# Strassen products for ten tile pairs, branch blocks as pieces, and two gate blocks from raw fp32 units

## The chip, the cores and the metric

The kernel runs on 8 cores of one Trainium2 chip, one program for all. The metric is the device time of the slowest core in microseconds. Cores don't talk to each other: each gets the tokens up to the end of its own block, and stores 128 rows of the result.

## The reference

One layer (DEPTH = 1) over 1024 tokens of width 1024, float32. Each core needs the projections for x and B of the state space branch over all earlier tokens (it recomputes the state), and all else for its own 128 tokens.

```
u = layer_norm(x) * (1 + scale) + shift
z, xbc, dt_raw, sc_b, sc_c, sc_x, sc_g = split(u @ w_in)
xbc = silu(causal_depthwise_conv(xbc, conv_ssm_w, conv_ssm_b))
y = ssd_chunked_scan(xh * dt, dt * a_head, bm, cm) + d_skip * xh
y = grouped_rms(y * silu(z)) * ssm_norm_w ;  y_a = y @ w_branch_a
v = causal_depthwise_conv(sc_c * sc_x, conv_sc_w)
y_b = (silu(sc_g) * sc_b * v) @ w_branch_b
g_a, g_b = split(sigmoid(u @ w_gate + b_gate))
mixed = (g_a * y_a + g_b * y_b) @ w_out
out = layer_norm(DN_ALPHA * x + gate * mixed, ln_g, ln_b)
```

## The kernel before

**Precision.** A product that must be exact enough is made of three float32r matmuls (`three`, L1089 to L1091): high x high, high x low, low x high part. ScalarE casts a raw unit of weights (128 x 1024) to its high part (`split_hi`, L504); GpSimd subtracts that from the raw unit and so makes the low part (`split_lo`, L677, four pieces of 256 columns; one unit by VectorE, L801). Window projections C, SCC, SCX (L1239) and the units of w_branch_b and w_out (WB, WO; L1114, L1256) are multiplied as raw fp32.

**Opening.** x is normalised, transposed (L1140), scaled and shifted into `uf` (L520), and split into `u2`, high and low. While the eight k tiles of u come, PE multiplies each with tiles 0 and 1 ("first", L1150, L1157). VectorE sums w_mod against c there (L782). Then the dt projection (L1196), 32 matmuls.

**Tiles.** 24 conv tiles of 128 output channels over 1024 tokens, three per group of heads (B, X, X), each into the PSUM pair i % 2: `P` is its first 512 tokens, `Q` its last 512, 8 k x 3 matmuls each. Then the tap on ScalarE (L566), three conv taps on VectorE (L884) that read the pair bank, silu (L576), and transposes T (L1229), which ScalarE (L602) or VectorE (L911) reads.

**Order.** `schedule()` writes one list of jobs, and each engine walks the same list, so every engine has the same order. Between tiles stand the jobs of the own tokens: Z, SG, SB, GT blocks (four units of 1024, 24 matmuls into one bank of `ows`), windows, WA (w_branch_a, two per group), and per group A, state, y, yT. `gate_mods` spreads the nine steps of the adaLN gate (L792 to L797) over groups 1 to 5. The tail after the last tile: GT 0, the last group, WB, the mix of branches (L1017, L1021), mT, WO, and the last layer norm.

**Rings.** `raw` has 3 places, `w_hi` and `w_lo` 5 each, windows 3 of their own; in the tail 8 more raw places. SyncE issues every load in the order of the units (`load_unit`, L417), and waits for the low part of the unit that had the place before.

Of the kernel before, what the change touches and what calls it, by code (L numbers as in the profile page):

```python
# [69 lines left out]
RAW, RING = 3, 5  # L70
TAIL_RAW = 8
TAIL_EARLY = 4
AHEAD = RING - 1
CV = 2
# [4 lines left out]
LO_COLS = HALF // LO_PARTS


def schedule():

    own = {
# [7 lines left out]
    }  # L92
    gate_mods = {5: (0,), 7: (1,), 8: (2,), 10: (3,), 11: (4,), 13: (5,), 14: (6,), 16: (7,), 17: (8,)}
    between = {16: [("qT", 0)], 19: [("gate", 0)], 22: [("qT", 1)]}
    jobs = [("first", 0), ("lo", ("P", 2, 0)), ("tap", 0), ("tap", 1),
# [3 lines left out]
    for i in range(3, 3 * GROUPS - 1):  # L99
        g, r = divmod(i, 3)  # L100
        jobs += [("P", i)] + (between.get(i, []) if r else [("A", g - 1)]) + [("Q", i), ("T", i - 1), ("tap", i)]
        jobs += own[i][0] + [("conv", i)] + own[i][1]
        jobs += [("mod", m) for m in gate_mods.get(i, ())] + [(("state", "y", "yT")[r], g - 1)]
        jobs += [("rms", g - 1)] if r == 2 else []

    i, g = 3 * GROUPS - 1, GROUPS - 1
    jobs += [("rms", g - 1), ("P", i), ("yT", g - 1), ("Q", i), ("tap", i), ("hi", ("WA", 2 * g - 1, 0)), ("conv", i),
             ("T", i - 1), ("WA", 2 * g - 2), ("GT", 0), ("T", i), ("WA", 2 * g - 1), ("A", g),
             ("state", g), ("WB", 0), ("y", g), ("WB", 1), ("yT", g), ("rms", g), ("WB", 2), ("WA", 2 * g), ("mix", 0),
             ("WB", 3), ("mT", 0), ("WA", 2 * g + 1), ("mix", 1), ("WO", 0), ("mT", 1), ("WO", 2), ("WO", 1), ("WO", 3)]  # L110
# [4 lines left out]
N_UNITS = {"first": 2, "P": 1, "Z": 4, "SG": 4, "SB": 4, "GT": 4,
           "WB": 2, "WA": 1, "WO": 2}
WHOLE = ("WB", "WO")
N_TFILLS = {"dt": 2, "dtT": 1, "decay": 1, "T": 2, "A": 1, "state": 1, "y": 1, "yT": 1, "qT": 1, "mT": 1, "gate": 2}
N_OFILLS = {"C": 1, "SCC": 1, "SCX": 1, "Z": 1, "SG": 1, "SB": 1, "GT": 1, "WB": 1, "WA": 1, "WO": 1}


def numbered():

    unit, tfill, ofill = {}, {}, {}
    n = t = o = 0
    for job in schedule():
        unit[job], tfill[job], ofill[job] = n, t, o
        n += N_UNITS.get(job[0], 0)
        t += N_TFILLS.get(job[0], 0)
        if job[0] in ("WB", "WO") and job[1] % 2:  # L130
            ofill[job] = ofill[(job[0], job[1] - 1)]
        else:
            o += N_OFILLS.get(job[0], 0)
    return unit, tfill, ofill, n
# [1283 lines left out]
```

## Time and profile before

| | us |
|---|---|
| median of 3 runs | 544.91 |
| lowest | 543.45 |
| span of the profiled execution, core 6, the slowest | 542.6 |
| spans of the eight cores in it | 539.7 to 542.6 |

The span is what the profile shows of one execution. A page lists busy time per engine, then the span in slices, DMA, the chain that ended last, and groups of instructions. PE is TensorE, DVE VectorE, ACT ScalarE, POOL GpSimd, SP SyncE.

### The profile page before, as it was taken

Reading aid. Unit: us, or ns where it says so; the run is one execution under the profiler, and the core shown is the slowest. Engines: PE = TensorE matmul, PEld = TensorE weight load, DVE = VectorE, ACT = ScalarE, POOL = GpSimd, SP = SyncE. Lnnn points to the kernel's source line nnn. Section 1 sums busy time; section 2 is a strip of 40 time slices with the busy share of each in tenths; the row PEclk is TensorE's granted clock in tenths of the full one; section 3 lists DMA queues with packets and bytes.
Section 4 is the critical chain, followed back from the end, with each engine's and each line's share of the span. In section 5 each row is a group of like instructions: output and inputs, shape, how many; then the busy total and the mean of one; then the engine's idle time right before and its main releaser. Section 6 shows DMA issues by size and latency. Waiting matters only on the chain.

```text
span 542.6 us, 6992 instructions; the slowest of 8 cores (539.7 to 542.6 us)
## 1 busy us (share of the span) xinstructions
PE 513.3 (95%) x2568; PEld 423.1 (78%) x2568; DVE 261.1 (48%) x403; ACT 231.6 (43%) x309; POOL 298.0 (55%) x427
## 2 busy tenths in 40 slices
...
GB/s 229 330 331 277 100 113 156 156 194 161 34 163 225 156 120 81 274 188 97 228 197 77 43 228 181 75 108 146 95 156 40 149 111 148 98 116 228 336 289 39
DMA packets 26341, 87.79 MB, mean 162 GB/s; under 512 B 2882, under 2 KB 3138, under 8 KB 26308
## 3 DMA queue, kind: packets, MB, share of 16 engines
...
HBM read 86.81 MB, written 0.52 MB: 161 GB/s over the span
## 4 chain that ended last, share of the span: by engine, by line
PE 92%; DMA 4%; SPq 1%; DVE 1%; ACT 0%; issue 0%; DVEq 0%; ACTq 0%
PE pair L1089 15%; PE pair L1091 15%; PE pair L1090 15%; PE ows L1239 8%; PE ows L1089 5%; PE ows L1091 5%; PE ows L1090 5%; PE tbs L1294 4%; DMA w_sc<-w_mod 4%; PE tbs L1229 4%; PE ows L1114 3%; PE pair L1150 3%; PE pair L1157 1%; PE ows L1256 1%; PE tbs L1302 1%; PE tbs L1140 1%
## 5 line engine op out<-in xcount | busy, mean ns | idle before, releaser
L677 POOL TENSOR_TENSOR w_lo<-raw,w_hi 128x256 fp32r<-128x256 f32 x344 | 250.8, 767 | 181.8 <-ACT w_hi L504 181.7
L1089 PE MATMUL pair<-u,w_hi 128*128 128x512 f32 x352 | 139.8, 397 | 0.0
L1091 PE MATMUL pair<-u,w_lo 128*128 128x512 f32 x352 | 137.3, 390 | 0.0
L1090 PE MATMUL pair<-u,w_hi 128*128 128x512 f32 x352 | 137.2, 390 | 0.0
L884 DVE SCALAR_TENSOR_TENSOR cv<-pair,par,cv 128x1023 f32<-128x1023 f32 (+2 forms) x72 | 92.0, 1279 | 25.7 <-ACT cv L566 24.0
L504 ACT CAST w_hi<-raw 128x1024 fp32r<-128x1024 f32 x87 | 88.3, 1044 | 30.8 <-DMA raw<-w_units 30.4
L1091 PEld LDWEIGHTS pair<-u,w_lo 128*128 128x128 f32 x352 | 66.1, 188 | 14.0
L1089 PEld LDWEIGHTS pair<-u,w_hi 128*128 128x128 f32 x352 | 66.1, 188 | 13.4 <-issue 0.2
L1090 PEld LDWEIGHTS pair<-u,w_hi 128*128 128x128 f32 x352 | 66.2, 188 | 13.2 <-issue 0.2
L911 DVE TENSOR_TENSOR xw<-tbs,wdec 128x512 f32<-128x512 f32 x32 | 20.6, 686 | 92.0 <-PE tbs L1229 92.0
L576 ACT ACTIVATE cv<-cv 128x1024 f32<-128x1024 f32 x23 | 24.3, 1060 | 81.9 <-DVE cv L884 81.8
L566 ACT ACTIVATE cv<-pair,par 128x1024 f32<-128x1024 f32 x24 | 29.0, 1212 | 69.7 <-PE pair L1091 67.2
L1239 PE MATMUL ows<-u_win,w_win 128*128 128x132 f32 x384 | 46.5, 276 | 0.0
L1239 PEld LDWEIGHTS ows<-u_win,w_win 128*128 128x128 f32 x384 | 45.2, 190 | 0.5
L1089 PE MATMUL ows<-w_hi,u 128*128 128x512 f32 x96 | 38.4, 400 | 0.0
L1091 PE MATMUL ows<-w_hi,u 128*128 128x512 f32 x96 | 37.5, 391 | 0.0
L1090 PE MATMUL ows<-w_lo,u 128*128 128x512 f32 x96 | 37.4, 390 | 0.0
L1005 DVE SCALAR_TENSOR_TENSOR ya<-ows,y_rstd,ya 128x512 f32<-128x512 f32 x12 | 9.0, 746 | 48.9 <-PE ows L1091 48.9
L602 ACT COPY bt<-tbs 128x512 f32<-128x512 f32 (+1 forms) x16 | 7.7, 535 | 46.6 <-PE tbs L1229 46.6
L1294 PE MATMUL tbs<-xw,bt 128*128 128x256 f32 x112 | 25.5, 379 | 0.0
L1229 PEld LDWEIGHTS tbs<-ident,cv 128*128 128x128 f32 x184 | 21.5, 141 | 3.1
L1229 PE MATMUL tbs<-ident,cv 128*128 128x128 f32 x184 | 24.0, 272 | 0.0
...
## 6 DMA issues: line engine op xcount, KB each, us to landing
raw<-w_units SPq DMA_DIRECT2D x92, 512.0 KB, 4.3
w_win<-w_windows SPq DMA_DIRECT2D x24, 512.0 KB, 6.1
w_sc<-w_mod SPq DMA_DIRECT2D x16, 512.0 KB, 20.8
raw_tail<-w_units SPq DMA_DIRECT2D x12, 512.0 KB, 10.5
xt<-x SPq DMA_DIRECT2D x8, 512.0 KB, 11.3
wm<-w_mod_gate SPq DMA_DIRECT2D x8, 512.0 KB, 4.6
...
x_own<-x SPq DMA_DIRECT2D x1, 512.0 KB, 9.9
```

Source lines behind the costliest of these rows:

```text
L504: a_.copy(hi_unit(n), raw_unit(n)).then_inc(hi_done, 1)
L566: a_.activation(cv[:, i % CV, :], pair[i % 2][:], ACT.Identity, bias=par[:, CONV_B + ct:CONV_B + ct + 1], scale=par[:, 4 * ct + 3:4 * ct + ...
L576: a_.activation(cv[:, i % CV, :], cv[:, i % CV, :], ACT.Silu).then_inc(silu_s, 1)
L677: last = g_.tensor_tensor(lo_unit(n)[:, j, cs], raw_unit(n)[:, j, cs], hi_unit(n)[:, j, cs], ALU.subtract)
L884: v.scalar_tensor_tensor(out=tile[:, k:SEQ], in0=pair[i % 2][:, 0:SEQ - k], scalar=par[:, c4 + 3 - k:c4 + 4 - k], in1=tile[:, k:SEQ], op0= ...
L911: ins = v.tensor_tensor(xw[:, 4 * k:4 * k + 4, cols].rearrange("p c (h d) -> p c h d", h=2), bank[:].rearrange("p (c h d) -> p c h d", c=4 ...
L1089: mm(bank, s_hi, m_hi, start=start, stop=False)
L1090: mm(bank, s_hi, m_lo, start=False, stop=False)
L1091: return mm(bank, s_lo, m_hi, start=False, stop=stop)
L1229: last = tr(bank[:, P * c:P * (c + 1)], cv[:, i % CV, HALF * h + P * c:HALF * h + P * (c + 1)], ident[:])
L1239: last = mm(bank[:, 0:WIN], w_win[:, w % WIN_RING, P * k:P * (k + 1)], u_win[:, k, :], start=k == 0, stop=k == KT - 1)
L1294: mm(bank[:, 0:GW], bt[:, c, :], xw[:, c, :], start=c == 0, stop=c == CH - 2)
```

## The change

**Products.** Tiles are taken in pairs, p = 0 to 11. Pair 0 is streamed with u as before, with the dt products in the same stage (`dt_part`). Pair 1 is multiplied plainly (N, four quarters of 24 matmuls). Pairs 2 to 11 are 2 x 2 block products: two tiles of weights, two halves of K, two halves of the tokens. Seven products (M:p.1 to M:p.7) of 4 k tiles x 3 matmuls of 512 columns stand for the eight. VectorE makes four sums of weights per pair in place in `raw_pair` (`add_weights`), ScalarE copies product 1 to `snap`, and VectorE combines the products in seven steps (c11, s6, u4, c12, u3, c22, c21) in SBUF and in the PSUM pairs. Once, four more operands of u (2, 3, 5, 6; four k tiles each) are made: 16 sums (US), 16 casts (U), 16 low parts (UL). A pair's raw weights have one place each (`raw_pair`), reloaded for the next pair after the last low part.

**Pieces.** All split weights are pieces of 512 columns in a ring of ten (14 in the tail). Branch blocks (Z, SG, SB, GT, WA) put only the high part there; the low part is written over the raw unit. Windows and blocks share three raw places (`raw_own`; 8 more in the tail).

**Gates.** GT:0 and GT:2 stay split; gate blocks 1 and 3 are GR, raw fp32 units against the fp32 `u_win`. All four gate blocks and all gate steps (mod) now stand in the tail.

**Orders.** Each engine has a written list of its own. The places around pair 5 and the tail of each:

```diff
+PE_ORDER = order("""
+first:0 SCC:0 SCX:0 dtT:0 N:0 C:0 N:1 T:0 SCC:1 N:2 SCX:1 decay:0 N:3 C:1 Z:0.0 T:1 M:2.1 T:2 Z:0.1 M:2.2 A:0 Z:0.2
+M:2.6 Z:0.3 M:2.5 state:0 SCC:2 M:2.3 T:3 M:2.7 SCX:2 M:2.4 y:0 SG:0.0 yT:0 M:3.1 T:4 WA:0 M:3.2 A:1 WA:1 M:3.6 C:2
...
+M:4.3 T:7 WA:3 M:4.7 Z:1.1 M:4.4 SCC:4 Z:1.2 M:5.1 T:8 M:5.2 A:2 Z:1.3 M:5.6 state:2 M:5.5 C:3 M:5.3 T:9 y:2 M:5.7 SCX:4
+SB:0.0 M:5.4 yT:2 M:6.1 T:10 WA:4 M:6.2 A:3 WA:5 M:6.6 C:4 M:6.5 M:6.3 T:11 M:6.7 state:3 SB:0.1 M:6.4 y:3 SB:0.2 SB:0.3
...
+y:6 M:11.7 C:7 SB:1.0 M:11.4 qT:0 SB:1.1 T:22 WB:0 SB:1.2 yT:6 SB:1.3 GT:0.0 WA:12 T:23 GT:0.1 WA:13 qT:1 WB:2 GT:0.2
+A:7 WB:1 GT:0.3 state:7 GT:2.0 GT:2.1 GT:2.2 y:7 WB:3 GT:2.3 GR:1.0 yT:7 GR:1.1 GR:1.2 GR:1.3 GR:3.0 WA:14 GR:3.1 gate:0
+GR:3.2 mT:0 GR:3.3 WA:15 WO:0 mT:1 WO:2 WO:1 WO:3
+""")
+DVE_ORDER = order("""
+conv:0.1 conv:0.2 conv:0.3 conv:1.1 SCX:0 conv:1.2 dt:0 conv:1.3 UL:0.3 C:0 UL:1.3 sum:2.1 US:0.2 US:1.2 US:2.2 US:3.2
+dt:1 dt:2 dt:3 US:0.5 dt:4 SCX:1 conv:2.1 lo:9 conv:2.2 dt:5 conv:2.3 decay:0 US:1.5 lo:12 UL:2.3 US:2.5 T:1 UL:3.3
+UL:0.5 US:3.5 sum:2.2 UL:1.5 T:2 UL:2.5 lo:15 UL:3.5 conv:3.1 lo:18 conv:3.2 C:1 conv:3.3 sum:2.3 c11:2 s6:2 UL:0.2
...
+sum:5.2 conv:9.1 sum:5.3 conv:9.2 T:8 conv:9.3 c11:5 sum:5.4 s6:5 lo:68 state:2 u4:5 C:3 sum:6.1 c12:5 y:2 conv:10.1
+u3:5 conv:10.2 SCX:4 conv:10.3 lo:72 sum:6.2 yT:2 c22:5 lo:75 T:10 WA:4 c21:5 sum:6.3 sum:6.4 conv:11.1 WA:5 conv:11.2
+c11:6 conv:11.3 s6:6 lo:81 C:4 u4:6 lo:84 c12:6 T:11 lo:86 conv:12.1 u3:6 conv:12.2 sum:7.1 state:3 conv:12.3 sum:7.2
...
+state:7 lo:185 WB:0 mod:6 y:7 GT:2.3 WB:1 yT:7 mod:7 GR:1.3 mod:8 WB:2 mix:0 GR:3.3 WB:3 mix:1 WO:1 WO:3
+""")
+SP_ORDER = order("""
...
+raw:74 raw:75 mod:2 xown:0 raw:76 late:0 raw:77 mod:3 raw:78 raw:79 mod:4 raw:80 raw:81 raw:82 raw:83 raw:84 mod:5
+raw:85 raw:86 mod:6 raw:87 raw:88 raw:89 raw:90 bias:2 mod:7 raw:91 raw:92 raw:93 mod:8 raw:94 raw:95 raw:96 bias:3
+""")
```

The product job on TensorE, what it waits for, the raw gate block, the weight sums, and the first and last steps of the combination:

```diff
+                elif kind == "M":
+                    p, m = i
+                    op, (of, half) = PRODUCTS[m][1], PRODUCT_BANK[m]
+                    wait_lo(pe, n)
+                    if m == 1:
+                        pe.wait_ge(conv_s, 3 * (2 * p - 1))
+                    elif m == 6:
+                        pe.wait_ge(snap_s, p - 1)
+                    elif m == 3:
+                        pe.wait_ge(str_s, steps(p, 2))
+                    elif m == 5:
+                        pe.wait_ge(conv_s, 3 * 2 * p)
+                    elif m == 4:
+                        pe.wait_ge(str_s, steps(p, 5))
+                    if p == 2 and op in (2, 3, 5, 6):
+                        wait_u_sum_lo(pe, op)
+                    for k in range(4):
+                        f = slice(P * k, P * (k + 1))
+                        last = three(pair[of][:, HALF * half:HALF * (half + 1)], part_of(n, 0)[:, f], part_of(n, 1)[:, f],
+                                     u7[k][:, op, 0, :], u7[k][:, op, 1, :], k == 0, k == 3)
+                    last.then_inc(used, 1)
...
+                elif kind == "GR":
+
+                    dst = bank(job) if i[1] else o_bank(job)
+                    pe.wait_ge(raw_in[raw_place[r]], 16 * raw_loads(r))
+                    for k in (2 * i[1], 2 * i[1] + 1):
+                        last = mm(dst[:], u_win[:, k, HALO:WIN], raw_unit(r)[:, HALF * (k % 2):HALF * (k % 2 + 1)], start=k == 0, stop=k == KT - 1)
+                    last.then_inc(whole_used, 1)
...
+                dst, first, second, op = {1: ((1, 0), (1, 0), (1, 1), ALU.add), 2: ((0, 0), (1, 0), (0, 0), ALU.subtract),
+                                          3: ((0, 1), (0, 1), (0, 0), ALU.subtract),
+                                          4: ((1, 0), (1, 1), (0, 0), ALU.subtract)}[step]
...
+                elif kind == "c11":
+
+                    dve.wait_ge(snap_s, i - 1)
+                    wait_used(dve, ("M", (i, 2)))
+                    v.tensor_tensor(pair[0][:, 0:HALF], pair[0][:, 0:HALF], snap[:, 0, :], ALU.add).then_inc(str_s, 1)
...
+                elif kind == "c21":
+
+                    wait_used(dve, ("M", (i, 4)))
+                    v.tensor_tensor(pair[1][:, 0:HALF], snap[:, 1, :], pair[1][:, 0:HALF], ALU.subtract).then_inc(str_s, 1)
```

Splits, tap and the gate rows:

```diff
             def split_lo(n):
-                pool.wait_ge(hi_done, split_count(n))
-                for j in range(2):
-                    for h in range(LO_PARTS):
-                        cs = slice(LO_COLS * h, LO_COLS * (h + 1))
-                        last = g_.tensor_tensor(lo_unit(n)[:, j, cs], raw_unit(n)[:, j, cs], hi_unit(n)[:, j, cs],
-                                                ALU.subtract)
+                pool.wait_ge(hi_done, n + 1)
+                for h in range(LO_PARTS):
+                    cs = slice(LO_COLS * h, LO_COLS * (h + 1))
+                    last = g_.tensor_tensor(part_of(n, 1)[:, cs], raw_block(n)[:, cs], part_of(n, 0)[:, cs], ALU.subtract)
                 last.then_inc(lo_pool, 1)
...
+                    if p == 0:
+                        wait_used(act, ("first", 0))
+                        act.wait_ge(mod_ready, 2 * KT)
+                    elif p == 1:
+                        wait_used(act, ("N", i))
+                    else:
+                        act.wait_ge(str_s, steps(p, 7 if i % 2 else 4))
...
             def load_gate_mod(m):
                 if m >= MOD_RING:
                     sp.wait_ge(gate_s, m - MOD_RING + 1)
+                else:
+                    wait_used(sp, ("M", (LAST, 6)))
```

## Rows read from the trace of the kernel before

**Rows 1.** The page: span, busy time of each engine, bytes moved in forty slices.
```profile
span 542.6 us, 6992 instructions; the slowest of 8 cores (539.7 to 542.6 us)
...
PE 513.3 (95%) x2568; PEld 423.1 (78%) x2568; DVE 261.1 (48%) x403; ACT 231.6 (43%) x309; POOL 298.0 (55%) x427
...
GB/s 229 330 331 277 100 113 156 156 194 161 34 163 225 156 120 81 274 188 97 228 197 77 43 228 181 75 108 146 95 156 40 149 111 148 98 116 228 336 289 39
```

**Rows 2.** Windows: stretch, length, each engine's busy us, clock, DMA share, GB/s.
```profile
34.00:60.00 26.00, 25.96 (x131) 21.87 (x132) 23.29 (x33) 18.54 (x35) 13.79 (x28) 1.00 0.82 260
...
244.30:298.50 54.20, 54.20 (x283) 46.17 (x282) 24.96 (x37) 21.63 (x28) 30.00 (x41) 1.00 0.48 149
...
34.00:535.70 501.70, 501.58 (x2536) 416.09 (x2536) 236.23 (x357) 217.99 (x293) 285.67 (x400) 1.00 0.50 154
```

**Rows 3.** Waits of TensorE: us in total, times, longest.
```profile
PE tbs L1140 <- ACT xt L508: 12.5, 2, 10.7
...
PE ows L1164 <- DMA c_row<-rows: 7.5, 1, 7.5
...
PE pair L1150 <- ACT u L525: 2.1, 1, 2.1
```

**Rows 4.** Chain of waits in order of time: start us, us, what.
```profile
43.19 1.83 PE pair L1150 x8
...
45.02 0.91 PE pair L1157 x4
...
45.93 0.87 PE tbs L1140 x8
...
106.37 1.80 PE ows L1239 x16
...
113.66 3.02 PE tbs L1294 x14
...
502.89 3.44 PE ows L1114 x8
```

**Rows 5.** VectorE with SBUF operands: lines' min/median/max ns, timeline, one group.
```profile
L820 DVE TENSOR_TENSOR u<-uf,u x9: 689/1099/1228, 32.4 to 57.0; 128x512 fp32r<-128x512 f32 x9
...
L968 DVE TENSOR_TENSOR e_s<-e_s,cbm x8: 691/736/867, 117.6 to 503.6; 128x512 f32<-128x512 f32 x8
...
48.55 1.44 POOL L721 TENSOR_TENSOR u<-uf,u 128x256 fp32r<-128x256 f32 x2
...
49.36 1.18 DVE L820 TENSOR_TENSOR u<-uf,u 128x512 fp32r<-128x512 f32 x1
...
L782 DVE CUSTOM_DVE_ANT_0 w_sc<-w_sc,ows,par 128x1024 f32<-128x1024 f32 x8 | 10.2, 1272 | 2.0 <-DMA w_sc<-w_mod 1.9
```

**Rows 6.** Groups by form: out<-in, shapes, count, busy us, mean ns, idle before.
```profile
L677 POOL TENSOR_TENSOR w_lo<-raw,w_hi 128x256 fp32r<-128x256 f32 x344 | 250.8, 767 | 181.8 <-ACT w_hi L504 181.7
...
L504 ACT CAST w_hi<-raw 128x1024 fp32r<-128x1024 f32 x87 | 88.3, 1044 | 30.8 <-DMA raw<-w_units 30.4 <-PE ows L1091 0.5
...
L525 ACT CAST u<-uf 128x512 fp32r<-128x512 f32 x16 | 9.1, 619 | 0.0
...
L566 ACT ACTIVATE cv<-pair,par 128x1024 f32<-128x1024 f32 x24 | 29.0, 1212 | 69.7 <-PE pair L1091 67.2 <-PE pair L1157 2.4
...
L884 DVE SCALAR_TENSOR_TENSOR cv<-pair,par,cv 128x1023 f32<-128x1023 f32 x24 | 30.6, 1276 | 24.0 <-ACT cv L566 24.0
...
L576 ACT ACTIVATE cv<-cv 128x1024 f32<-128x1024 f32 x23 | 24.3, 1060 | 81.9 <-DVE cv L884 81.8
...
L957 DVE TENSOR_TENSOR tz<-ows,bg_row 128x512 f32<-128x512 f32 x3 | 2.1, 688 | 1.0 <-PE ows L1091 1.0
```

**Rows 7.** Waits of SyncE's queue, and DMA issues with KB and us to landing.
```profile
SPq L417 <- POOL w_lo L677: 351.7, 77, 21.2
...
raw<-w_units SPq DMA_DIRECT2D x92, 512.0 KB, 4.3
...
w_win<-w_windows SPq DMA_DIRECT2D x24, 512.0 KB, 6.1
```

More of the change, by code:

```diff
@@ L68 @@
 N_ROWS = R_C + D
[L70 to L74, printed above, removed]
+PIECES = 10
+TAIL_PIECES = 4
+RAWS = 3
+TAIL_RAWS = 8
+PAIRS = 12
 X_BY_SCALAR = 5
 MOD_RING = 2
-WIN_RING = 3
 LO_PARTS = 2
 LO_COLS = HALF // LO_PARTS
-def schedule():
-    own = {
[7 rows of a table removed]
[L92 to L95, printed above, removed]
[3 rows of a table removed]
[L99 to L110, printed above, removed]
-    return jobs
@@ L114 @@
-WINDOWS = ("C", "SCC", "SCX")
[L115 to L119, printed above, removed]
-def numbered():
[L124 to L134, printed above, removed]
+K_ORDER = (0, 4, 1, 5, 2, 6, 3, 7)
@@ new lines @@
+""")
[3 more added lines that the diff above has]
+UL:0.5 US:3.5 sum:2.2 UL:1.5 T:2 UL:2.5 lo:15 UL:3.5 conv:3.1 lo:18 conv:3.2 C:1 conv:3.3 sum:2.3 c11:2 s6:2 UL:0.2
+sum:2.4 UL:1.2 UL:2.2 UL:3.2 state:0 u4:2 lo:24 c12:2 sum:3.1 u3:2 conv:4.1 SCX:2 conv:4.2 lo:27 y:0 conv:4.3 yT:0
+sum:3.2 c22:2 lo:30 c21:2 T:4 WA:0 conv:5.1 sum:3.3 conv:5.2 WA:1 conv:5.3 c11:3 s6:3 sum:3.4 C:2 lo:36 u4:3 lo:39 c12:3
@@ new lines @@
+c22:6 y:3 c21:6 SB:0.3 sum:7.3 conv:13.1 c11:7 conv:13.2 lo:94 conv:13.3 yT:3 s6:7 sum:7.4 lo:97 u4:7 WA:6 c12:7 T:13
+conv:14.1 WA:7 conv:14.2 u3:7 conv:14.3 sum:8.1 c22:7 c21:7 SCX:5 sum:8.2 conv:15.1 sum:8.3 T:14 conv:15.2 c11:8
+conv:15.3 sum:8.4 s6:8 lo:113 state:4 u4:8 C:5 sum:9.1 c12:8 y:4 conv:16.1 u3:8 conv:16.2 lo:117 conv:16.3 sum:9.2 c22:8
+c21:8 sum:9.3 yT:4 lo:120 T:16 WA:8 conv:17.1 sum:9.4 conv:17.2 c11:9 WA:9 conv:17.3 lo:126 s6:9 SCX:6 u4:9 lo:129 c12:9
+T:17 lo:131 conv:18.1 u3:9 conv:18.2 sum:10.1 state:5 conv:18.3 sum:10.2 c22:9 y:5 c21:9 sum:10.3 conv:19.1 c11:10
@@ new lines @@
+conv:19.2 C:6 conv:19.3 yT:5 lo:139 s6:10 sum:10.4 lo:142 u4:10 WA:10 c12:10 T:19 conv:20.1 WA:11 conv:20.2 u3:10
+conv:20.3 sum:11.1 c22:10 c21:10 sum:11.2 conv:21.1 sum:11.3 conv:21.2 T:20 conv:21.3 c11:11 sum:11.4 s6:11 state:6
+u4:11 SCX:7 c12:11 y:6 conv:22.1 u3:11 conv:22.2 mod:0 conv:22.3 c22:11 C:7 qT:0 c21:11 T:22 mod:1 conv:23.1 mod:2
+conv:23.2 yT:6 conv:23.3 lo:171 WA:12 SB:1.3 T:23 lo:175 mod:3 qT:1 WA:13 lo:177 mod:4 lo:181 lo:183 GT:0.3 mod:5
+state:7 lo:185 WB:0 mod:6 y:7 GT:2.3 WB:1 yT:7 mod:7 GR:1.3 mod:8 WB:2 mix:0 GR:3.3 WB:3 mix:1 WO:1 WO:3
@@ new lines @@
+""")
+WINDOWS = ("C", "SCC", "SCX")
+BLOCKS = ("Z", "SG", "SB", "GT")
+WHOLE = ("WB", "WO", "GR")
+GATES = ("GT", "GR")
+N_SLOTS = {"first": 4, "N": 1, "M": 1, "Z": 2, "WA": 2, "SG": 2, "SB": 2, "GT": 2}
+N_RAWS = {"C": 1, "SCC": 1, "SCX": 1, "Z": 1, "WA": 1, "SG": 1, "SB": 1, "GT": 1, "GR": 1, "WB": 2, "WO": 2}
+N_TFILLS = {"dtT": 1, "decay": 1, "T": 2, "A": 1, "state": 1, "y": 1, "yT": 1, "qT": 1, "mT": 1, "gate": 2}
+GT_BANKS = (2, 5, 1, 0)
+O_BANKS = {("SCC", 0): 1, ("C", 0): 1, ("WB", 0): 3, ("WB", 1): 3, ("WB", 2): 4, ("WB", 3): 4, ("WA", 14): 5, ("WA", 15): 2,
+           ("WO", 0): 0, ("WO", 1): 0, ("WO", 2): 1, ("WO", 3): 1}
@@ L137, in tile_kind, with ring @@
+def ring(n_all, n_tail, size, extra, extra_first):
+    own = [(n_tail + k) % size for k in range(size)]
+    more = [size + k for k in range(extra)]
+    tail = more + own if extra_first else own + more
+    place = [n % size if n < n_tail else tail[(n - n_tail) % len(tail)] for n in range(n_all)]
+    before = [max([m for m in range(n) if place[m] == place[n]], default=None) for n in range(n_all)]
+    return place, before
 def tile_kind(i):
```

1265 lines of the change are left out of this document (746 added, 519 removed), and 10 rows, old and new, of tables (jobs, own).

## Prediction

> **What bounds the kernel now.** I read the page's totals first [rows 1]: TensorE (PE) is busy 95% of the span, every other engine 43 to 55%. The windows [rows 2] say where the missing 5% lies: before 34 us, while DMA brings x and w_mod, and after 535.7 us, in the last normalisation. Between them PE is busy 501.6 of 501.7 us at a granted clock of 1.00, the higher of its levels. The waits of PE [rows 3] agree: three, all in the opening. So from 34 us the time is the number of matmuls times their spacing. Spacing comes from the chain of waits [rows 4], not from the "mean ns" of the groups, because overlapping matmuls read 390 ns each there: eight float32r matmuls of 512 columns take 1.83 us, 0.229 each; eight records of raw fp32 matmuls of 512 columns 3.44 us, 0.43 each, two records per matmul, so 0.86. A window projection takes 1.80, eight transposes 0.87, a state 3.2.
>
> **What leaves PE.** A tile pair was 2 x 48 float32r matmuls; seven products of 4 x 3 are 84. Ten pairs save 120 x 0.229 = 27.5 us. Pair 1 (N) and pair 0 (first) keep their counts. A gate block of 24 float32r matmuls, 5.5 us, becomes 8 raw fp32 ones, 16 records x 0.43 = 6.9 us; two blocks add 2.8. The dt products move into the streaming stage: 32 x 0.229 = 7.3 us leave the gap after it and return inside it, because there PE is already full [rows 2]; a k step takes 1.83 + 0.91 + 0.87 = 3.6 us on PE [rows 4] and would take 4.5, against 2 x 1.28 + 0.16 + about 1.1 = 3.8 on VectorE (DVE) [rows 5]. So zero. PE work: -27.5 + 2.8 = -24.7 us, and 542.6 - 24.7 = 517.9 if PE never waits. Moves and splits cost nothing on PE itself.
>
> **What the others gain, per three pairs in the middle**, M:5.1 to M:8.1. PE does there 252 products at 0.229 = 57.7 us, two branch blocks 11.0, four WA 5.5, six windows 10.8, two states 6.9, six T 5.1, and y, A and yT 3.8: 101 us. Weight slots of 512 columns number 45; eight of their low parts are on VectorE, 37 on GpSimd (POOL) at 2 x 0.77 [rows 6], with masks and roots some 62 us, 61%, near the 57% of before [rows 2]. ScalarE (ACT) goes from 1.04 per 1024 columns to 0.62 per 512 [rows 6]: 45 x 0.62, six taps of 1.21, six silus of 1.06 [rows 6], three snapshots of 0.59, tables and small copies, some 57 us. Both have room. DVE: 18 conv taps 23.0; 21 combinations of products, each with one PSUM operand, at 0.69 [rows 6] 14.5; T, WA, C, SCX, state, y, yT, SB 24; and 12 weight sums and 8 low parts with both operands in SBUF. The price of such an SBUF pair lies between 0.69 and 1.23, the ends of the u subtraction [rows 5]. I take 0.8, near the 0.74 median of e_s [rows 5], because POOL's duty is unchanged there; 20 x 0.8 = 16. Sum 77 us of 101: no bound by amount, but 77% where it was 46% [rows 2], and in one fixed order.
>
> The row at 49.36 us shows why the price varies [rows 5]: POOL ran a subtraction from 48.55 to 49.99, and DVE's started inside it and took 1.18 instead of 0.69. The Trainium skill (SBUF — State Buffer, section "SBUF: two separate sides") makes this an exclusive lock, the later one blocked until the other's instruction ends; by it DVE would have ended at 49.99 + 0.69 = 50.68, and it ended at 50.54, so the trace nearly agrees. That rule speaks against this change, which gives DVE about 94 such operations.
>
> **Where PE waits anew.** The order is laid beside PE's by hand, each operation from its row.
> (a) Opening. SCC:0 needs the bank freed by the second copy of dt, 2 x 0.57 after the stream: 1.2 us. N:0 needs tap 0 and three conv taps, 1.21 + 3 x 1.28 after that; two windows and dtT cover all but 0.9. decay waits 0.6 for the dt chain.
> (b) Operand wave. M2.6 waits for the fourth low part of operand 5 (UL:3.5 on DVE). Before it DVE has 9 conv taps 11.5, SCX, C, decay and T 9.2, dt some 8, and 21 SBUF pairs 16.8: 46 us after the first tap at about 69.5, and some 4 us of its own waits: 119.5. PE reaches it at 117.5. Wait 2; each 0.1 us on the SBUF price moves it by 2. POOL, which makes operand 6 after each step of operand 5, and ACT with its 16 casts run beside this and are needed only by M2.4.
> (c) Then M2.5 needs tile 3's conv: three taps 3.84, a low part 0.8, C 1.46 = 6.1, against M2.6 and Z0.3, 4.1. Wait 2. At M3.1 tile 4's conv is behind SCX and y: 1.5.
> Sum of the opening: 8.
> (d) Middle. Two loops per pair, here for pair 5. First: M5.3 -> c12 0.69 -> tap 10 1.21 -> three taps 3.84 -> M6.1, with y (1.8, after PE's), u3 0.69 and SCX 1.35 between them in DVE's queue: 10.0 us, while PE has T, y, M5.7, SCX, a quarter block, M5.4 and yT, 11.1. Second: M5.4 -> c21 -> tap 11 -> three taps -> M6.5. Ahead of c21 in the queue stand a low part, a sum, yT, c22, a low part, T:10 and WA:4 (0.3 to 0.8 each operation), the last two waiting for PE: c21 ends 6.7 us after M5.4. Then two sums, taps 1, WA:5 (PE gives it at 9.8), tap 2, c11, tap 3: 13.8, and PE's own work there is 14.4. So the loops close with 1.1 and 0.6 us left. A third loop is the ring of three raw places, now shared by windows and blocks: from the end of WA:3 to Z:1.2 PE has M4.7, Z1.1, M4.4 and SCC, 8.7 us; reload, cast and subtraction take 4.3 [rows 7] + 0.62 + 1.53, and for the second half 0.62 to 1.53 more: 7 to 8. This pattern occurs three times. I put 2 us on the whole middle; the lower end is nothing, the upper 2 us for each of nine pairs, were all margins overdrawn.
> (e) Tail. Modulation of the gate moves here (nine operations on DVE, eight of them 1024 columns wide, about as long as a conv tap). T:23 waits 0.8 for tile 23's silu, mT:1 0.7 for the last mix, after tanh and WB:3. The loads: 28 units and six rows of w_mod_gate, 18 MB, in about 50 us, 356 GB/s, where the trace never moved more than 339 in a slice [rows 1]; eleven places ahead (20 us of PE) absorb that. I put 2. If the places are filled late it is 5.
> Sum of waits: 8 + 2 + 2 = 12. Span 517.9 + 12 = 529.9. The runs' median, 544.91, stands 2.3 above this execution's span, so 532.2; I say 532.0.
>
> SP's loads now stand in one written list. A gate row (mod) waits there for DVE's step two before, and every raw unit behind it waits too, for which ACT, POOL and in the end PE wait; that is why the upper end of (e) is 5. Before, SP waited 352 us on POOL [rows 7], and PE for none of it [rows 3].
>
> **Rivals.**
> 1. Forecast: PE remains the bound, waits 8 to 17 us, 528 to 537. Chance 0.50.
> 2. The planned order holds everywhere, waits at most 5: 517.9 + 2.3 + 0 to 5, 520 to 525. For: the covers in (d) close by my rows. Against: (b) and (c) don't. 0.12.
> 3. The two DVE loops run late. Each SBUF pair at 1.1 instead of 0.8 puts 5 x 0.3 = 1.5 into the second loop, 0.9 of it uncovered, 9 x 0.9 = 8, and 21 x 0.3 = 6 into (b): waits 12 + 14 = 26, so 546; at 0.95 it is 12 + 1.4 + 3 = 16.4, so 537. For: u's subtraction had 1.10 as its median [rows 5]. 0.18, centred on 541.
> 4. Loads late: the raw ring misses 1.5 us three times and three more by windows landing in 6.1 [rows 7], and the tail 5 to 8 behind the mod rows: waits 12 + 4.5 + 4.5 + 4: 545, or 540 by half. 0.11.
> 5. The other side: slower than before. One mechanism, DVE in the second loop: every SBUF pair blocked for a whole POOL instruction, 0.69 + 0.72 = 1.41 [rows 5]. Then five in a loop add 3.1, 2.5 uncovered, and 21 in the wave add 13: waits 9 x 2.5 + 13 + 12 = 48, so 568. It decides from 24.7 us of waits on, where 21 x + 9 (5 x - 0.6) = 12.7, x = 0.27, a price of 1.07. For it: half of u's subtractions took 1.1 or more [rows 5]; against: e_s, deep in the middle, never passed 0.87. 0.09. The lock of the Trainium skill's page "SBUF — State Buffer" would give this case.
>
> **How the numbers follow.** A measurement tells about 2% from no change: 534.0 and 555.8. Faster: all of rival 2, 0.7 of the forecast, a little of 3 and 4: 0.12 + 0.35 + 0.04 = 0.51. Slower by over 2%: 0.05 of rival 5 and 0.02 of 3, 0.07. Within: 0.42. The range, 521 to 549, leaves out 0.03 of rival 2 below and above it rival 5 and the ends of 3 and 4, 0.16.
>
> **What would show it.** The three matmul lines into the pair banks fall from 352 records to 280 for M and 32 for N, still spaced 0.229 in the chain; the raw gate blocks show 32 records at 0.43. PE's busy time from the stream's begin to the last matmul is 24 to 25 us lower. The waits of PE name DVE once or twice near M2.6 and M2.5, 2 us each; if they name DVE's conv or its combinations at every pair, rival 3 holds, and the mean of the sums and low parts tells it from rival 5. Waits on raw, or on casts that waited for raw, are rival 4. The prediction is wrong if PE's work falls by another amount, or if PE waits less than 5 or more than 17 us in all.

## The result and the profile after

| | us |
|---|---|
| kernel after, four runs | 548.90, 550.43, 560.84, 567.55; median 555.63 |
| kernel before, beside it | 544.88 median |
| ratio | 1.010, interval 1.0074 to 1.0125 |
| span of the profiled execution after, core 4, the slowest | 548.7 |
| spans of its eight cores | 539.7 to 548.7 (before: 539.7 to 542.6) |

The forecast was 532.0, with a range up to 549. The change made the kernel 1% slower. Two of these four runs, one of the four of before, four of the five of e2 below and all of e3 had a lower TensorE clock on some cores over a long stretch, and every ratio here leaves such runs out.

The page after, for comparison with [rows 1]:

```profile
span 548.7 us, 7248 instructions; the slowest of 8 cores (539.7 to 548.7 us)
...
PE 501.7 (91%) x2432; PEld 398.8 (73%) x2432; DVE 387.2 (71%) x567; ACT 265.9 (48%) x439; POOL 326.5 (60%) x403
...
PEclk9999999999989999999999999999999999999898
DMA  8996333132414345543333453244335399999951
GB/s 230 330 336 198 116 115 116 39 116 82 149 50 147 110 116 156 153 119 110 99 94 116 155 177 93 76 133 136 89 106 191 91 300 289 301 339 285 282 221 38
```

PE has 136 records less, as it should: 120 and 48 float32r matmuls gone, 32 raw records come. Yet its busy time fell by 12 us and the span rose. The DMA row stands at 9 over six slices in the tail.

The waits of PE on core 4 (us in total, times, longest), against [rows 3]:

```profile
PE pair L1463 <- ACT u L771: 5.1, 1, 5.1
PE pair L1417 <- POOL lo_more L935: 3.1, 2, 2.1
PE pair L1417 <- issue: 1.8, 1, 1.8
PE ows L1417 <- DVE lo_own L1081: 1.6, 1, 1.6
PE pair L1417 <- DVE cv L1174: 1.4, 2, 0.8
PE pair L1463 <- POOL w_parts L935: 1.2, 1, 1.2
...
PE ows L1597 <- ACT dt_raw L810: 1.1, 1, 1.1
PE tbs L1668 <- ACT bt L858: 1.0, 3, 0.3
```

The 1.1 is SCC:0 (forecast 1.2), the 1.6 and 1.8 stand before M:2.6 and M:2.5 (2 and 2), the two cv waits, 0.6 and 0.8, before N:0 (0.9) and M:3.1 (1.5). So the waits that the prediction placed after the stage are there, near its sizes. The 1.2 for y_g, just ahead of M:3.1, was not in it. New is what stands before the stage (L1463) and in the tail (lo_more).

Windows of core 4, with the columns of [rows 2]:

```profile
155.50:159.00 3.50, 3.49 (x9) 2.79 (x10) 3.00 (x6) 1.57 (x2) 1.70 (x3) 0.52 0.09 33
182.60:283.00 100.40, 100.05 (x511) 84.08 (x511) 72.99 (x110) 51.23 (x85) 64.07 (x83) 1.00 0.43 121
283.00:383.60 100.60, 100.25 (x512) 84.04 (x511) 72.65 (x107) 51.16 (x84) 64.89 (x82) 1.00 0.40 121
460.60:541.70 81.10, 75.78 (x271) 46.90 (x268) 47.32 (x68) 25.20 (x44) 32.91 (x40) 0.98 0.85 265
```

Three pairs in the middle take 100.4 where 101 was reckoned, and PE idles 0.35 there: VectorE's two loops close at 73% duty. In the tail PE idles 5.3 of 81.1.

**Two marks for every kernel.** The 24 first taps (ScalarE, one per tile) say when tile 0 and tile 23 are multiplied; the last WO matmul says when PE ends. A stretch is counted from start to start. Core 4 of after, and before's core 6:

```profile
L825 ACT ACTIVATE cv<-pair,par x24: 1198/1209/1232, 72.2 to 465.4; 128x1024 f32<-128x1024 f32 x24
...
L1624 PE MATMUL tbs<-raw_more,m_f x16: 379/379/379, 538.1 to 541.3; 128*128 128x256 f32 x16
```

```profile
L566 ACT ACTIVATE cv<-pair,par x24: 1196/1209/1227, 60.4 to 489.3; 128x1024 f32<-128x1024 f32 x24
```

The first tap of before, with the 7.3 us of dt products that the stage now holds, would be 67.7 on that core and 66.4 as a mean over the cores (first tap 59.1). After has 72.2, and 72.7 as a mean: 6.3 late. From tap 23 to the last matmul it takes 75.9 on core 4 and 73.1 on core 7.

**The slowest core.** The view of the cores of after:

```profile
core 0: 546.4 us, clock 0.987
...
core 4: 548.7 us, clock 0.990
...
core 7: 539.7 us, clock 0.998
```

The mean clock differs where it did not before. Core 4 in order of time, PE alone, shows why (start us, us, what, and the idle before):

```profile
154.31 0.41 PE L1677 MATMUL tbs<-ident,y_g 128*128 128x128 f32 x2 [1.19 <-DVE y_g L1317]
155.51 0.77 PE L1417 MATMUL pair<-u,w_parts 128*128 128x512 f32 x1 [0.78 <-DVE cv L1174]
156.07 0.63 PE L1418 MATMUL pair<-u,w_parts 128*128 128x512 f32 x1
156.50 0.63 PE L1419 MATMUL pair<-u,w_parts 128*128 128x512 f32 x1
...
158.98 0.39 PE L1419 MATMUL pair<-u,w_parts 128*128 128x512 f32 x1
159.22 0.39 PE L1417 MATMUL pair<-u,w_parts 128*128 128x512 f32 x1
```

After two waits close together the clock stands at the lower level, 1.2 GHz: starts come 0.43 apart instead of 0.23 for eight matmuls, 1.6 us lost. It happens again at 517, behind the two waits for lo_more (1.0 and 2.1). Seven of the eight cores show such a drop ahead of PE's end, between 30 and 39, at 127, 155, 498, 511 or 517 us; core 7 shows none. In before no core has one. The three longest cores, 0, 4 and 6, have two each, the others one or none. The waits alone don't decide it: all eight cores wait 1.6 us at M:2.6, and only cores 1, 5 and 6 have the drop at 127. There it costs little, because the wait of 1.8 at M:2.5 is then gone.

### The profile page after: what moved, and what is told of

The parts are those of the page before. It is cut to its first block, busy times and chain, and to the rows that moved or that the text cites. A ratio compares the mean times of both kernels' runs of the same rounds, so it can differ in the third digit from the quotient of the medians.

```text
span 548.7 us, 7248 instructions; the slowest of 8 cores (539.7 to 548.7 us)
## 1 busy us (share of the span) xinstructions
PE 501.7 (91%) x2432; PEld 398.8 (73%) x2432; DVE 387.2 (71%) x567; ACT 265.9 (48%) x439; POOL 326.5 (60%) x403
## 4 chain that ended last, share of the span: by engine, by line
PE 79%; DVE 7%; DMA 7%; POOL 4%; issue 2%; ACT 1%; SPq 0%; DVEq 0%; ACTq 0%
PE pair L1417 13%; PE pair L1419 13%; PE pair L1418 13%; PE ows L1597 7%; DMA raw_more<-w_units 5%; PE tbs L1662 4%; PE ows L1417 4%; PE ows L1418 3%; PE ows L1419 3%; PE tbs L1587 3%; PE pair L1463 3%; DMA xt<-x 2%; POOL w_parts L935 2%; DVE cv L1174 1%; PE pair L1480 1%
## 5 line engine op out<-in xcount | busy, mean ns | idle before, releaser
L935 POOL TENSOR_TENSOR w_parts<-raw_pair,w_parts 128x256 fp32r<-128x256 f32 x156 | 127.0, 837 | 55.7 <-ACT w_parts L753 55.6
L935 POOL TENSOR_TENSOR lo_own<-raw_own,w_parts 128x256 fp32r<-128x256 f32 x112 | 92.2, 848 | 71.5 <-ACT w_parts L753 71.4
L1417 PE MATMUL pair<-u,w_parts 128*128 128x512 f32 x312 | 127.1, 407 | 3.5 <-issue 1.8
L1419 PE MATMUL pair<-u,w_parts 128*128 128x512 f32 x312 | 123.6, 396 | 0.0
L1418 PE MATMUL pair<-u,w_parts 128*128 128x512 f32 x312 | 123.6, 396 | 0.0
L1417 PEld LDWEIGHTS pair<-u,w_parts 128*128 128x128 f32 x312 | 59.1, 189 | 17.6 <-issue 3.9
L753 ACT CAST w_parts<-raw_own 128x512 fp32r<-128x512 f32 x84 | 48.6, 623 | 43.9 <-DMA raw_own<-w_units 36.6
L1419 PEld LDWEIGHTS pair<-u,w_parts 128*128 128x128 f32 x312 | 59.1, 189 | 14.0
L1418 PEld LDWEIGHTS pair<-u,w_parts 128*128 128x128 f32 x312 | 59.2, 190 | 12.2
L753 ACT CAST w_parts<-raw_pair 128x512 fp32r<-128x512 f32 x78 | 47.5, 621 | 23.8 <-PE ows L1419 9.2
L1597 PEld LDWEIGHTS ows<-u_win,raw_own 128*128 128x128 f32 x384 | 46.2, 190 | 3.1 <-ACT dt_raw L810 1.6
L1597 PE MATMUL ows<-u_win,raw_own 128*128 128x132 f32 x384 | 47.0, 276 | 1.1 <-ACT dt_raw L810 1.1
L1076 DVE TENSOR_TENSOR raw_pair<-raw_pair 128x512 f32<-128x512 f32 x40 | 33.6, 839 | 11.6 <-DMA raw_pair<-w_tiles 7.3
L935 POOL TENSOR_TENSOR lo_more<-raw_more,w_parts 128x256 fp32r<-128x256 f32 x32 | 26.3, 855 | 15.3 <-ACT w_parts L753 15.3
## 6 DMA issues: line engine op xcount, KB each, us to landing
raw_more<-w_units SPq DMA_DIRECT2D x30, 512.0 KB, 14.3
uf<-w_mod SPq DMA_DIRECT2D x16, 512.0 KB, 19.1
xt<-x SPq DMA_DIRECT2D x8, 512.0 KB, 10.6
```

Of the source, the lines that this page charges most:

```text
L753: a_.copy(part_of(n, 0), raw_block(n)).then_inc(hi_done, 1)
L935: last = g_.tensor_tensor(part_of(n, 1)[:, cs], raw_block(n)[:, cs], part_of(n, 0)[:, cs], ALU.subtract)
L1076: v.tensor_tensor(raw_pair[:, dst[0], dst[1], :], raw_pair[:, first[0], first[1], :], raw_pair[:, second[0], second[1], :], op).then_inc(s ...
L1417: mm(dst, s_hi, m_hi, start=start, stop=False)
L1418: mm(dst, s_hi, m_lo, start=False, stop=False)
L1419: return mm(dst, s_lo, m_hi, start=False, stop=stop)
```

## The experiments

All ratios are to the kernel before on the same chip; e5 to e8 ran on another chip than the other experiments.

| run | ratio | interval |
|---|---|---|
| after | 1.0100 | 1.0074 to 1.0125 |
| e1_dt_behind | 0.9957 | 0.9939 to 0.9974 |
| e2_late_last | one run, 542.46 beside 543.96 | |
| e3_few_load | no ratio | |
| e4_combo | 0.9919 | 0.9897 to 0.9941 |
| e5_aligned | 1.0017 | 1.0004 to 1.0031 |
| e6_before_pad | 1.0135 | 1.0120 to 1.0150 |
| e7_combo_dt | 0.9868 | 0.9851 to 0.9884 |
| e8_combo_all | 0.9801 | 0.9786 to 0.9815 |
| e9_sums_sbuf | 0.9924 | 0.9902 to 0.9946 |
| e10_wdt_early | 0.9843 | 0.9798 to 0.9889 |
| e11_x_own_early | 0.9911 | 0.9877 to 0.9944 |
| e12_before_pad64 | 1.0128 | 1.0108 to 1.0148 |

### The opening: e1, e9, e10

e1 takes the dt products out of the stage again, with what came with them:

```diff
-            act.wait_ge(c_bank_s, 1)
-            for h in range(2):
-                hs = slice(HALF * h, HALF * (h + 1))
-                a_.copy(c_b[:, hs], ows[:, hs]).then_inc(c_copied, 1)
...
-                    v.tensor_tensor_reduce(out=w_sc(kt, a), in0=w_sc(kt, a), in1=c_b[:], scale=1.0, scalar=start,
+                    v.tensor_tensor_reduce(out=w_sc(kt, a), in0=w_sc(kt, a), in1=ows[:], scale=1.0, scalar=start,
...
-first:0 SCC:0 SCX:0 dtT:0 N:0 C:0 N:1 T:0
+first:0 N:0 SCC:0 SCX:0 dtT:0 C:0 N:1 T:0
```

> The changed kernel with its opening put back: the dt products stand behind the streaming stage again as one block, the sums against c read the broadcast row from PSUM, and GpSimd splits unit 3 before it makes the low part of w_dt; TensorE takes N:0 before SCC:0, and the order lists of ScalarE and VectorE have their dt steps after the first taps. Same PE work. Theory A (the late start is the cost: the first full-speed k step begins at 38.0 us instead of 34.0 because two broadcast copies, the w_dt split and sums of 1.74 instead of 1.27 us stand ahead of it): the stage begins within 1 us of 34, the 7.3 us of dt products come out of it and stand behind it, and cover the wait for the first bank; 3.5 to 5 us faster than the changed kernel, ratio to before about 1.002. Theory B (the chain only moves: the wave of operand sums on VectorE, which is busy without a gap from 102 to 125 us, decides when M:2.6 begins): the start is earlier, M:2.6 still begins within 1 us of 125, and the time changes by less than 1 us.

1.4% faster than after, 7.8 us, more than theory A asked for. The first tap comes at 58.9 as a mean, as in before (59.1). Theory B falls: M:2.6 moved with it, from 124.3 to 117.4 as a mean. e1 has several edits in one; e9 and e10 put one each back into the fastest kernel (e8, below).

> The fastest kernel so far (combined, dt steps first, u_win and bt placed behind xt) with one part of the opening put back as in the changed kernel: ScalarE copies the broadcast row c to SBUF ahead of the normalisation, and VectorE's 16 sums read it there instead of PSUM. Theory A (the sums are the cost of the late start, 1.74 us instead of 1.27 each because both operands and GpSimd's splits share SBUF): the first tap comes 3 to 4 us later than at 58.4, the time rises by as much. Theory B (the dt products and the w_dt split inside the stage are the cost): less than 1 us.

> The same fastest kernel with the other part put back: the split of w_dt stands ahead of the u tiles on ScalarE and ahead of unit 3 on GpSimd. Theory A (sums in SBUF are the cost): less than 0.5 us. Theory B (the split stands in the way of unit 3): the first tap 2 to 3 us later. The rest of the 6.3 us of the opening, if neither has it, belongs to the dt products inside the stage.

e9 puts the lines struck out of e1's first diff back. e10, which also moves the cast of w_dt on ScalarE ahead of the u tiles:

```diff
             split_lo(2)
-            split_lo(3)
-            for k in range(1, KT):
-                u_mask(k)
-                u_lo(k - 1)
             pool.wait_ge(wdt_hi_s, 1)
             g_.tensor_tensor(wdt[:, :, HEADS:2 * HEADS], wdt_raw[:], wdt[:, :, 0:HEADS], ALU.subtract).then_inc(wdt_lo_s, 1)
+            split_lo(3)
+            for k in range(1, KT):
+                u_mask(k)
+                u_lo(k - 1)
```

e9 costs 1.2%, 6.7 us, and its first tap comes at 65.3 as a mean against 58.4: the whole delay of the opening, and twice what was expected. e9 also has ScalarE's two copies of c, but on its slowest core they end at 11.85, and the normalisation behind them waits for its statistics until 14.43, so they are not the delay. In e10 the first tap is at 58.6, so the w_dt split has no part in it; its ratio lies 0.4% higher, within its interval. And as e9 alone has the whole 6.3 to 6.9, the dt products inside the stage cost nothing, as was forecast.

How the sums do it stands in the groups. VectorE's sums, after and e1 (busy us, mean ns):

```profile
L1045 DVE CUSTOM_DVE_ANT_0 uf<-uf,c_b,b_scale 128x1024 f32<-128x1024 f32 x8 | 11.5, 1433 | 0.0
L1045 DVE CUSTOM_DVE_ANT_0 uf<-uf,c_b,par 128x1024 f32<-128x1024 f32 x8 | 11.4, 1421 | 0.1
```

```profile
L1041 DVE CUSTOM_DVE_ANT_0 uf<-uf,ows,b_scale 128x1024 f32<-128x1024 f32 x8 | 10.2, 1273 | 0.5 <-DMA uf<-w_mod 0.4
L1041 DVE CUSTOM_DVE_ANT_0 uf<-uf,ows,par 128x1024 f32<-128x1024 f32 x8 | 10.1, 1268 | 0.0
```

GpSimd's groups in the opening, first before, then after:

```profile
L677 POOL TENSOR_TENSOR w_lo<-raw,w_hi 128x256 fp32r<-128x256 f32 x8 | 6.0, 782 | 0.0
L714 POOL TENSOR_TENSOR uf<-uf,par 128x16 f32<-128x16 f32 x16 | 3.5, 217 | 13.0 <-ACT uf L520 13.0
```

```profile
L972 POOL TENSOR_TENSOR uf<-uf,par 128x16 f32<-128x16 f32 x16 | 12.4, 787 | 6.9 <-ACT uf L767 6.9
L935 POOL TENSOR_TENSOR w_parts<-raw_pair,w_parts 128x256 fp32r<-128x256 f32 x8 | 10.9, 1391 | 0.0
```

VectorE itself loses little, 0.16 us a sum. GpSimd loses the rest: a mask of 16 columns goes from 217 to 787 ns, a split from 782 to 1391. Each mask and each u low part stands in the chain from u to PE. With c in PSUM the sum has one SBUF operand, and GpSimd runs at its own pace: e8 and e9, which differ in this edit alone, have 216 and 838 ns a mask. The Trainium skill (SBUF — State Buffer, section "SBUF: two separate sides") names an instruction of VectorE with two SBUF inputs, against one of GpSimd that reads SBUF, as a case for its exclusive lock. Core 4 of after agrees: two sums of VectorE run from 40.14 to 42.62, and two masks of 16 columns take 2.45 us beside them, where e8's take 0.43 (start us, us):

```profile
40.14 1.27 DVE L1045 CUSTOM_DVE_ANT_0 uf<-uf,c_b,par 128x1024 f32<-128x1024 f32 x1
...
41.34 1.28 DVE L1045 CUSTOM_DVE_ANT_0 uf<-uf,c_b,b_scale 128x1024 f32<-128x1024 f32 x1
...
40.24 2.45 POOL L972 TENSOR_TENSOR uf<-uf,par 128x16 f32<-128x16 f32 x2 [0.57 <-ACT uf L767]
```

### The tail: e2, e3, e11

```diff
-raw:74 raw:75 mod:2 xown:0 raw:76 late:0 raw:77 mod:3 raw:78 raw:79 mod:4
+raw:74 raw:75 mod:2 raw:76 raw:77 mod:3 raw:78 raw:79 mod:4
...
-raw:97 raw:98 raw:99 raw:100 raw:101 raw:102 raw:103
+raw:97 raw:98 raw:99 raw:100 raw:101 raw:102 raw:103 xown:0 late:0
```

> The changed kernel with the loads of x_own and of the two broadcast rows of the last norm (1.5 MB, read only in the last 10 us) moved from 460 to 464 us to the end of SyncE's list. Theory A (tail bound by its loads: 8.5 us of waits, DMA share 0.96 or more from 440 to 517 us at about 300 GB/s): 1.5 MB less ahead of the raw units is 5 us at 300 GB/s, of which the tail gives back 2 to 5. Theory B (the tail waits for the order of steps on VectorE, GpSimd and ScalarE, not for bytes): within 0.5 us of the changed kernel.

e3 keeps the order and leaves bytes out: six gate rows and 16 units of the tail are loaded with 64 of their 1024 columns, so its output is not the layer's.

```diff
-                    sp.dma_start(wm[m % MOD_RING][:], w_mod_gate[m]).then_inc(mod_in[m % MOD_RING], 16)
+                    mc = slice(0, D if m < MOD_RING else 64)
+                    sp.dma_start(wm[m % MOD_RING][:, mc], w_mod_gate[m][:, mc]).then_inc(mod_in[m % MOD_RING], 16)
...
+                cols = slice(0, 64) if r >= raw_tail_0 and before is not None and raws[before][0][0] in WHOLE + WINDOWS else slice(0, 2 * HALF)
+                sp.dma_start(raw_unit(r)[:, cols], w_units[r][:, cols]).then_inc(raw_in[raw_place[r]], 16)
```

> Leaves work out: in the tail, rows 2 to 7 of w_mod_gate and 16 of the 39 raw units are loaded with 64 of their 1024 columns only, so that their products use what the place held before. Every DMA, wait and instruction is still there, about 10 MB of the 24 MB of the tail are not. Theory A (bytes bound the tail): the waits for raw_more and w_mod_gate go, 460 to 548 us gets 6 to 8.5 us shorter, 541 to 543 us in all. Theory B (steps bound it): less than 2 us.

The tail can be read by itself; in both profiles all cores have the clock at 1.00 there. From tap 23 to the last matmul every core of e3 takes 69.5 or 69.6; e2's cores take 69.5 to 70.3, after's 71.8 to 75.9. Core 6 of e3:

```profile
L1626 PE MATMUL tbs<-raw_more,m_f x16: 379/379/379, 529.6 to 532.9; 128*128 128x256 f32 x16
```

So 69.5 is the floor set by work, and the tail of after stands above it by 2.3 to 6.4 us, 4.2 as a mean (6 to 8.5 were expected). e3 keeps every wait, so bytes are what holds it. e2 gives nearly all of it back, with 1.5 MB out of the way. But the moved jobs also had SyncE wait for PE and VectorE, 1.1 and 0.9 us on core 4 of after, and e2 moves these waits with the bytes: how the two share is not shown. The chain of after names the place (start us, us, what):

```profile
462.46 10.39 DMA raw_more<-w_units
...
495.90 14.91 DMA raw_more<-w_units
510.84 0.63 ACT w_parts_tail L753
511.54 4.55 POOL lo_more L935 x4
```

The DMA issues of after, then of e8, where x_own comes last (KB each, median us to landing); e2 has 10.5, as before had for its tail units:

```profile
raw_more<-w_units SPq DMA_DIRECT2D x30, 512.0 KB, 14.3
```

```profile
raw_more<-w_units SPq DMA_DIRECT2D x30, 512.0 KB, 10.6
```

> The same fastest kernel with the loads of x_own and the two rows of the last norm back where the changed kernel has them, in the middle of the tail's loads. Theory A (tail bound by bytes in order): from the tap of tile 23 to the last matmul 73 to 75 us instead of 70, TensorE waits for raw_more, its low parts or the gate rows, and the time rises by 3 to 5. Theory B: less than 1.

Put back into the fastest kernel the early x_own costs 1.1%, 6 us, somewhat over the 3 to 5 expected; core 0, the slowest, takes 77.4 from tap 23 (454.2) to the last matmul (531.6), and PE waits there again for lo_more, 2.9 in two, with a clock drop behind them; the other cores take 72.1 to 74.7, e8's 69.2 to 71.0. Theory A, with the same reserve as for e2.

### The spacing of matmuls: e5, e6, e12

With the waits subtracted (what a start comes late against the usual distance to the one before), PE's work from the first tap on is 474.0 in before (core 0) and 454.9 in after (core 7, dt products added): 19.1 less, not 24.7, good to about 0.6. The groups have it, PE by form, after (busy us, mean ns; before's same three are 397, 390, 390):

```profile
L1417 PE MATMUL pair<-u,w_parts 128*128 128x512 f32 x312 | 127.1, 407 | 3.5 <-issue 1.8 <-DVE cv L1174 1.4 <-DVE u L646 0.3
L1419 PE MATMUL pair<-u,w_parts 128*128 128x512 f32 x312 | 123.6, 396 | 0.0
L1418 PE MATMUL pair<-u,w_parts 128*128 128x512 f32 x312 | 123.6, 396 | 0.0
```

From start to start, two float32r matmuls of 512 columns stand 0.2275 apart in before and 0.2324 in after, in every stage up to 450 us, whatever the other engines do: with all three idle it is 0.2271 and 0.233. Windows and states are unchanged. What differs in both kernels is where the tensors lie. In before u2, w_hi and w_lo begin at the same offset within 2048 bytes of a partition; in after u_win, 4224 bytes, lies between u7 and w_parts, which is 128 bytes off.

```diff
     u_own = place("u_own", [P, 2, 4, P], F32R)
-    u_win = place("u_win", [P, KT, WIN])
     w_parts = place("w_parts", [P, PIECES, HALF], F32R)
...
-    bt = place("bt", [P, CH - 1, P])
...
     xt = place("xt", [P, CH, D])
+    u_win = place("u_win", [P, KT, WIN])
+    bt = place("bt", [P, CH - 1, P])
```

> The changed kernel with two SBUF tensors, u_win (4224 bytes per partition) and bt (3584), placed behind xt. Nothing else differs. With them in their old places every split weight of the changed kernel begins 128 bytes off the 2048 byte grid of u7, where in the kernel before u2, w_hi and w_lo all lay on one grid. Theory A (the place of the operands sets the spacing): float32r matmuls of 512 columns, at a mean spacing of 0.232 us in the changed kernel against 0.2275 before, come back to 0.2275, over some 1,200 of them 5 us of PE work; 4 to 6 us faster than the changed kernel, groups of the M lines at 390 ns instead of 396. Theory B (the spacing comes from the load on the other engines or from products of 12 instead of 24 matmuls): spacing and time unchanged.

> The kernel before with an unused tensor of 128 bytes per partition between u2 and raw, so that all split weights lie 128 bytes off the grid of u2, as in the changed kernel. Theory A (placement): spacing goes from 0.2275 to 0.232 for some 1,350 float32r matmuls, 5 to 6 us slower than before, ratio about 1.010. Theory B (engine load or product length, both unchanged here): ratio 1.000.

```diff
     w_sc = place("w_sc", [P, 2, KT, D], at=u_at)
+    place("pad", [P, 32])
     raw = place("raw", [P, RAW, 1024])
```

> The kernel before with a pad of 64 bytes per partition instead of 128 between u2 and raw. If any step off the grid costs the same, 1.0135 as with 128 bytes and a spacing of 0.2327; if the size of the step matters, a spacing between 0.2275 and 0.2327 or above.

e5, e6 and e12 in the same view:

```profile
L1416 PE MATMUL pair<-u,w_parts 128*128 128x512 f32 x312 | 125.5, 402 | 2.1 <-DVE cv L1173 1.4 <-issue 0.7
L1418 PE MATMUL pair<-u,w_parts 128*128 128x512 f32 x312 | 122.2, 392 | 0.0
```

```profile
L1090 PE MATMUL pair<-u,w_hi 128*128 128x512 f32 x352 | 141.4, 402 | 0.0
L1092 PE MATMUL pair<-u,w_lo 128*128 128x512 f32 x352 | 138.9, 395 | 0.0
```

```profile
L1091 PE MATMUL pair<-u,w_hi 128*128 128x512 f32 x352 | 139.1, 395 | 0.0
```

Theory A, in both directions. The pad makes before 1.35% slower, 7.3 us, at a spacing of 0.2327; moving two tensors makes after 0.8% faster, 4.5 us, at 0.2281. 64 bytes cost what 128 cost, 1.28%, though the spacing differs by kind of product: 0.2335 into the pair banks, 0.229 in the branch blocks, where e6 has 0.2327 and 0.233. The first operand, u2 or u7, stands at the same address in all these kernels, so whether the offset between the two tensors counts or the address of the weights by itself is not separated.

### Together: e4, e7, e8

e4 has e1's and e2's edits and these; e7 adds the last pair:

```diff
-U:1.3 T:0 exp:0 SCC:1 silu:1 ln:0
+U:1.3 exp:0 ln:0 T:0 SCC:1 silu:1
...
-C:0 UL:1.3 sum:2.1 US:0.2 US:1.2 US:2.2 US:3.2 dt:1 dt:2 dt:3
+C:0 UL:1.3 sum:2.1 dt:1 dt:2 dt:3
...
-lo:4 lo:5 lo:6 lo:7 lo:8 US:0.6
+lo:4 lo:5 lo:6 lo:7 US:0.2 US:1.2 US:2.2 US:3.2 lo:8 US:0.6
...
-C:0 UL:1.3 sum:2.1 dt:1 dt:2 dt:3
+C:0 UL:1.3 dt:1 dt:2 dt:3 sum:2.1
```

> Both edits before (opening put back, late loads last), and besides: exp and ln of dt ahead of T:0 on ScalarE, the dt steps ahead of the sums of operand 2 on VectorE, and these four sums on GpSimd, which idled from 80 to 99 us. If the costs are separate waits that add: 4 for the start, 3 for the tail, 1 to 3 for the operand wave, so 540 to 543 us, 1 to 2% faster than the changed kernel and level with or below before. If one wait only uncovers the next (VectorE's wave for the opening, bytes for the tail): less than 4 us in all.

> The combined kernel of the first four runs with one more swap in VectorE's list: the dt steps 1 to 3 ahead of the first weight sum of pair 2, which waited 4.5 us for its load there. Theory A (decay, for which TensorE waited 2 to 3 us on most cores, is late through this): the wait at decay goes, 2 to 3 us faster than the combined kernel, 537. Theory B (VectorE's wave decides anyway): M:2.6 begins no earlier and the time stays at 540.

> The kernel of the run before this one, with u_win and bt placed behind xt too. Theory A (placement): 4 to 6 us below that run, 531 to 533, 2% below the kernel before. Theory B: level with that run.

The costs add only in part: e4 is 1.8% below after, 9.8 us, where e1 alone gave 7.8 and e4's tail is 3.2 shorter than e1's as a mean. It left a wait of 2 to 3 us at decay on most cores, for dt steps behind a weight sum whose load was late; e7 swaps them and gains 0.5%, 2.7 us. e8 adds the placement, 0.7% more, 3.6 us. e8's median is 532.74, 2.0% below before: the gain that the change holds when nothing is given back. PE's work from the first tap is 448.8 there (core 0), 25.2 below before. Its largest waits are still the 1.6 and 1.8 at M:2.6 and M:2.5, where VectorE and GpSimd are busy 23.9 and 23.3 of the 24 us from 100 to 124.

## Why the prediction was wrong

Forecast of the span 529.9, measured 548.7 on core 4.

- **What leaves PE: the count right, the duration wrong.** "Moves and splits cost nothing on PE itself" failed. Every product was costed at 0.229 from a row of before, but they run at 0.232 where the weights lie 128 bytes off. PE's work fell by 19.1, not 24.7: 5.6 us. With e8's placement it falls by 25.2, as worked out, raw gates included.
- **The dt move and "so zero": the sum's row was the wrong one.** The products themselves fit, and e9 shows that nothing else is to blame. Missed was the edit beside it, that the sums read c from SBUF. I took 1.28 from [rows 5], a row with an operand in PSUM (`w_sc<-w_sc,ows`). And I asked only what VectorE pays; GpSimd, busy in that stage with masks and splits, paid 609 ns a split and 570 a mask. 6.3 us as a mean over the cores; on core 4 4.5 against the core that the sum started from.
- **Waits of the opening (a) to (c): the sum right, with some luck.** Forecast 8, measured about 7.6, of which 1.2 ahead of M:3.1 was not in it. The wait at M:2.6 came to 1.6 for 2, but not by its terms: the 21 SBUF pairs ahead of it took 21.3 us, 1.01 each, not 16.8, which by the prediction's own rule adds 4. VectorE's other work was some 3 shorter, and PE too came 2 later than forecast, counted from the first tap. The dear ones, from the first tap to M:2.6 on core 4:

```profile
L646 DVE TENSOR_TENSOR u<-uf,u 128x512 fp32r<-128x512 f32 x8 | 9.9, 1246 | 0.0
L635 DVE TENSOR_TENSOR uf<-uf 128x512 f32<-128x512 f32 x4 | 4.1, 1030 | 0.0
```

- **Middle (d): right.** Forecast 2, measured 1 to 1.5. The SBUF pairs came to 0.84 (sums) and 0.90 (low parts) for my 0.8, and both loops closed. Rivals 3 and 5 are out there. But the lock that rival 5 named is what the opening paid, with GpSimd as the one that was blocked.
- **Tail (e): wrong.** "Eleven places ahead absorb that" failed: 2 forecast, 6.9 measured on core 4 (2.1 ahead of tap 23, 6.4 behind it, less 1.6 of clock). The sum of bytes counted units and gate rows, and left out the 1.5 MB of x_own and the norm rows, which stand in the middle of the same list. Rival 4 had this size, 5 to 8, and put it on the wait for mod rows; e2 puts it on those three loads.
- **Not in the forecast: the clock after a wait.** Two drops on core 4, 1.6 us each. A wait was priced at its length; some cost 1.6 more, each core elsewhere, and the time is the worst of eight.
- **Slips that change nothing.** The most that a slice moved in [rows 1] is 336 GB/s, not 339; the steps of the first loop in (d) add up to 9.6, not 10.0; half of rival 4's extra gives 538.7, not 540.

Added on core 4: 5.6 + 4.5 + 4.9 (tail beyond 2) + 3.2 - 0.4 - 0.8 = 17.0 of the 18.8. The placement is in the opening's 4.5 too, by some 0.5. The remaining 2 us I can't place. That a drop is caused by the waits ahead of it was read from where they stand (before, without waits, has none) and not tested by itself; why the same wait is followed by a drop on one core and not on another stays open.
